# Activation tiles moved from 192 to 160 bytes over their weight tiles, modulo 256

## The edit

The 64-byte tile `fac` moves from ahead of `xres` to behind `gates`, and a pad of 32 bytes takes its place. So `xres`, `opa`, `ybuf`, `gu`, `hid` and the small tiles behind them start 32 bytes lower, and the tiles from `dist` on 32 bytes higher. The pads ahead of `xin`, `opb` and `dil` (64 bytes each) go, so that these tiles start 32 bytes lower as well; the pads ahead of `mo2`, `d_raw` and the tiles behind `pad_b` are set so that they stay where they were. `g_raw`, `g_hi` and `g_lo` stay. Activations are then 160 bytes over their weights modulo 256. `mo3` moves with `opa`, and their difference stays 0; `opa` and `dil` stand 160 over `mo2`. No instruction is changed, added or left out.

```diff
@@ -122,7 +122,7 @@
     g_lo = sb("g_lo", [P, 2, KT, 256], F32R)
     nmax = sb("nmax", [P, 2, 8])
     zsum = sb("zsum", [P, 2, 8])
-    fac = sb("fac", [P, 2, 8])
+    sb("pad_x_res", [P, HALF_LINE])
     xres = sb("xres", [P, KT, T])
@@ -159,6 +159,7 @@
     gates = sb("gates", [P, TT, 48])
+    fac = sb("fac", [P, 2, 8])
     dist = sb("dist", [P, 384])
@@ -177,12 +178,11 @@
-    sb("pad_mo2", [P, 4 * HALF_LINE], on=over)
+    sb("pad_mo2", [P, 3 * HALF_LINE], on=over)
     mo2_hi = sb("mo2_hi", [P, 4, T], F32R, on=over)
     mo2_lo = sb("mo2_lo", [P, 4, T], F32R, on=over)
     over.close()
     over = ExitStack()
-    sb("pad_xin", [P, 2 * HALF_LINE], on=over)
     xin_hi = sb("xin_hi", [P, KT, T + 64], F32R, on=over)
@@ -203,17 +203,16 @@
     over_b = ExitStack()
-    sb("pad_opb", [P, 2 * HALF_LINE], on=over_b)
     opb_hi = sb("opb_hi", [P, KT, T], F32R, on=over_b)
     opb_lo = sb("opb_lo", [P, KT, T], F32R, on=over_b)
-    sb("pad_d", [P, 2 * HALF_LINE], on=over_b)
+    sb("pad_d", [P, 3 * HALF_LINE], on=over_b)
     d_raw = sb("d_raw", [P, 2, 2, D], on=over_b)
@@ -203,17 +203,16 @@
-    sb("pad_b", [P, 4096 + 4 * HALF_LINE], on=over_b)
+    sb("pad_b", [P, 4096 + 3 * HALF_LINE], on=over_b)
@@ -236,7 +235,6 @@
-    sb("pad_dil", [P, 2 * HALF_LINE], on=over_b)
     dil_hi = sb("dil_hi", [P, 4, T], F32R, on=over_b)
@@ -252,7 +250,7 @@
-    sb("over_b_extent", [P, 12288 + 4 * HALF_LINE])
+    sb("over_b_extent", [P, 12288 + 3 * HALF_LINE])
```

## What the kernel has to compute

```python
def first_block(x, ...):
    for layer in range(DEPTH):              # layer 0: short convolution, layer 1: sparse attention
        h = h + mixer(rms_norm(h, norm))
        h = h + swiglu(rms_norm(h, f_norm[layer]), f_w_gu[layer], f_w_down[layer])
    return rms_norm(h, final_norm)

def swiglu(h, w_gu, w_down):                # hidden width 2816
    g, u = jnp.split(h @ w_gu, 2, axis=-1)
    return (jax.nn.silu(g) * u) @ w_down

def second_block(x, c, ...):
    h = modulate(rms_norm_2(x, g_mix), sh_m, sc_m)
    x = x + gt_m * token_mixer(h, w_in, ..., w_out)    # dilated attention and an mLSTM
    h = modulate(rms_norm_2(x, g_ffn), sh_f, sc_f)
    x = x + gt_f * swiglu_2(h, w_gate, w_up, w_down)
    return x
```

## Where the time went without the edit

| | us |
|---|---|
| median of 3 runs | 952.3 |
| lowest, highest | 945.64, 955.9 |
| the profiled execution | 945.12 |
| its span | 943.4 |
| PE busy in it | 925.0 (98%) |
| PEld (weight loads) busy | 891.2 (94%) |
| DVE busy | 710.5 (75%) |
| ACT busy | 490.4 (52%) |

### Profiler output for the unedited kernel

How to read it: one execution, slowest core, us unless ns; L and a number is a source line. 1 busy time by engine, 2 the same in 40 slices (tenths; PEclk the granted TensorE clock), 3 DMA queues, 4 the chain that set the end, 5 groups by cost and what they waited for, 6 DMA issues and landing times.

```text
span 943.4 us, 19360 instructions
## 1 busy us (share of the span) xinstructions
PE 925.0 (98%) x7852; PEld 891.2 (94%) x7852; DVE 710.5 (75%) x1135; ACT 490.4 (52%) x717; POOL 86.9 (9%) x132
## 2 busy tenths in 40 slices
PE   8999999999999999899999999999999999999998
PEld 8999999999999987599999999999998999999997
DVE  5897877777779978968777777798976767556564
ACT  6444644444456558845444444548666664443441
POOL 7000000000000032510000000030000000000000
PEclk9999999999999999999999999999999999999999
DMA  8856768686847732056687868445535446654711
GB/s 270 281 179 235 257 199 289 226 299 218 305 158 266 259 110 90 1 185 237 221 273 237 290 222 299 132 135 179 172 99 178 161 148 228 212 189 157 234 54 46
DMA packets 129852, 186.99 MB, mean 198 GB/s; under 512 B 6400, under 2 KB 100992, under 8 KB 129792
## 3 DMA queue, kind: packets, MB, share of 16 engines
q1 hardware_dynamic: 122016, 159.69, 51.2%
q0 software_dynamic: 6912, 25.17, 7.4%
q10 hardware_dynamic: 864, 1.29, 0.4%
HBM read 185.09 MB, written 1.05 MB: 197 GB/s over the span
## 4 chain that ended last, share of the span: by engine, by line
PE 87%; DVE 4%; ACT 3%; DMA 3%; issue 1%; SPq 1%; DVEq 0%; ACTq 0%
PE ps L1928 44%; PE ps L2006 19%; PE ps L1924 13%; PE ps L1926 4%; DMA g_raw<-in_a_w_in 2%; ACT g_hi L698 1%; DMA w_v<-in_cmp_w_v 1%; PE ps L2135 1%; PE ps L2082 1%; PE ps L2200 1%; PE ps L2215 1%; DVE g_lo L1205 0%; ACT opb_hi L716 0%; SPq L535 0%; ACT e_odd L912 0%
## 5 line engine op out<-in xcount | busy, mean ns | idle before, releaser
L1928 PE MATMUL ps<-opa_hi,g_hi 128*128 128x256 f32 x864 | 221.7, 280 | 2.4 <-ACT g_hi L698 1.0
L1928 PE MATMUL ps<-opa_lo,g_hi 128*128 128x256 f32 x864 | 213.7, 277 | 0.0
L1928 PE MATMUL ps<-opa_hi,g_lo 128*128 128x256 f32 x864 | 176.2, 277 | 0.0
L1323 DVE TENSOR_TENSOR g_lo<-g_raw,g_hi 128x2048 fp32r<-128x2048 f32 x54 | 123.8, 2293 | 69.3 <-ACT g_hi L772 69.3
L1928 PEld LDWEIGHTS ps<-opa_hi,g_hi 128*128 128x128 f32 x864 | 162.4, 188 | 6.0 <-issue 3.2
L1928 PEld LDWEIGHTS ps<-opa_lo,g_hi 128*128 128x128 f32 x864 | 159.3, 188 | 0.1
L2006 PE MATMUL ps<-hid_hi,d_hi 128*128 128x256 f32 x528 | 146.4, 277 | 2.2 <-issue 2.1
L2006 PE MATMUL ps<-hid_lo,d_hi 128*128 128x256 f32 x528 | 145.9, 276 | 0.0
L2006 PE MATMUL ps<-hid_hi,d_lo 128*128 128x256 f32 x528 | 145.9, 276 | 0.0
L1205 DVE TENSOR_TENSOR g_lo<-g_raw,g_hi 128x2048 fp32r<-128x2048 f32 x54 | 123.6, 2290 | 24.8 <-ACT g_hi L698 21.1
L1928 PEld LDWEIGHTS ps<-opa_hi,g_lo 128*128 128x128 f32 x864 | 134.6, 188 | 0.0
(11 more groups left out here) (345 smaller groups left out, 1808.3 us busy)
## 6 DMA issues: line engine op xcount, KB each, us to landing
g_raw<-in_f_w_gu SPq DMA_DIRECT2D x44, 1024.0 KB, 8.8
ada_raw<-in_w_ada POOLq DMA_DIRECT2D x48, 512.0 KB, 6.7
d_raw<-in_f_w_down SPq DMA_DIRECT2D x22, 1024.0 KB, 5.1
g_raw<-in_w_in SPq DMA_DIRECT2D x14, 1024.0 KB, 8.2
g_raw<-in_w_gate SPq DMA_DIRECT2D x11, 1024.0 KB, 7.4
g_raw<-in_w_up SPq DMA_DIRECT2D x11, 1024.0 KB, 9.5
d_raw<-in_w_down SPq DMA_DIRECT2D x11, 1024.0 KB, 5.3
g_raw<-in_a_w_in SPq DMA_DIRECT2D x8, 1024.0 KB, 7.6
```

Of the source, the lines that this page charges most:

```text
L1323: dve.tensor_tensor(part_view(g_lo, g0 + r, True), raw_cols(c % 2, r % 2, True), part_view(g_hi, g0 + r, True).bitcast(F32), ALU.subtract) ...
L1928: mm = pe.matmul(pair(b)[:, a, :], wt[:, a * P:(a + 1) * P], xt, **st)
```

## On the chip

The edit cost 1.3% of the run time.

The changed kernel takes 964.18 us (median of 5 runs, 962.31 to 964.94), the kernel before 952.3 us (945.64 to 955.9). The ratio is 1.0127, with a 95% interval of 1.0087 to 1.0167: slower, by 12 us or 1.3%. The profiled execution of the changed kernel took 964.94 us with a span of 963.2 us, at a granted clock of 0.999. That is close to its median. The profiled execution of before took 945.12 us, which is 7 us under its median, so the two traces differ by more (19.8 us) than the medians do.

The account below looks back on a forecast made before the run. TensorE bounds the kernel, with four matmul lines about 755 of 943.4 us of the chain; the likeliest change of 0 us gives 951 us, range 915 to 983 us, with half the excess gone 930 and a clash 981.

Parts of the forecast that it names:

- no change: Whole kernel: the likeliest case, 160 changes nothing, 0 us, 951 us; chance 0.40 for within 1%.
- slower by over 1%: Whole kernel: the outcome of a time more than 1% above the kernel before; chance 0.26.
- the part of it over the 106.7 ns of 256 columns: FFN loops: at most 6.6 ns of each 113.3 ns matmul distance, 5.8%, could be a price of the addresses.
- The strongest way to a slower end: FFN loops: 160 makes the two reads clash and the distance rises from 113.3 to 117.9 ns, 981 us.
- differences of 0, 64 and 192 cost the same within a per cent: Trace before: 72 matmuls, 24 at 0, took 8.73 us against 8.75 at 192; 48 at 64 took 5.66 or 5.44.
- odd number of half lines of 32 bytes: Operand addresses: what sets 160 apart from differences of 0, 64 and 192, and which no row shows; no size given.
- the slower case: The four matmul lines of the chain: 4% of 755 us on top, 981 us.

## Review

### Why the prediction was wrong

The prediction was no change, 951 us, with 26% for slower by over 1%. The changed kernel took 964.18 us against 952.3 us, 1.3% more.

**The main cause.** The change put 160 bytes instead of 192 between the activations that stream and the weights that are loaded, modulo 256. At 160 TensorE needs 118.7 ns from one matmul to the next in the loops of the first two FFNs. At 192 it runs there at 113.3 ns, or in a second, slower rhythm at 117.8 ns. It is the difference that does this, not where either operand starts. With the changed layout moved up by 32 bytes as a whole, so that the activations had their old start again, the steps stayed at 5.70 us for 48 matmuls and 2.85 us for 24, and the kernel took 963.23 us. With the old layout moved down by 32 bytes as a whole the kernel took 951.36 us, the same as before (955.83 us in that comparison) within the interval of the ratio (0.9926 to 1.0012). With 160 kept everywhere but in the down products, by moving their weights alone, exactly these fell back, from 2.85 to 2.73 us for 24; the gate and up steps between them rose from 5.70 to 5.76 us, and the kernel took 960.81 us. Clock, instructions and the other engines have no part in it: the granted clock was 0.999 in both profiles, both have 7852 matmuls, and one split of a weight tile took 2292 ns on VectorE after and 2293 ns before, while TensorE's busy time rose from 925.0 to 949.5 us. Nor does the access of another engine at the same moment set the distance: in the loop of the changed kernel's first FFN (131 to 280 us) it averages 118.7 ns over the 1207 distances with VectorE or ScalarE at work and 118.5 ns over the 48 with both idle.

**What was right.** The prediction said that TensorE bounds the kernel, that the change can act only through the distance from matmul to matmul, and that the part of it over the 106.7 ns of 256 columns is what addresses could touch. All of this held: that part was 6.6 ns in the profile of before and became 12 ns. The Trainium skill, TensorE: Matmul & The Clock Gate, section Back-to-back issue gap, gives N / 2.4 + 2.5 ns for an isolated gap at the 2.4 GHz clock and says that in a stream of weight loads and matmuls the spacing is set by both operations; by its formula 256 columns would be 109.2 ns, an estimate from that page. The runs here, which are such streams, show 113.3 ns at best and 118.7 ns at 160, so the measurement decides. The strongest way to a slower end was named too, with a distance of 117.9 ns: that at 160 the two reads clash. That the distance rises is shown; that a clash is the reason is not.

**The step that failed.** The prediction held that differences of 0, 64 and 192 cost the same within a per cent, and took from this that 160 would most likely cost nothing. The rows could not carry that. They were 8.73 us for 72 matmuls of which only 24 were at a difference of 0, against 8.75 us for 72 at 192: both are 121 ns from matmul to matmul, start included, not the 113.3 ns of the loops. In the changed kernel, where 120 of these 144 matmuls stand at 160, the same two pieces read 8.72 us. A piece that reads the same at 192 and at 160 says nothing of the difference; the loops, where most of the time is, had one difference only. The single matmuls of the trace before show that neither piece was in the fast rhythm. The 72 at 192 stood 117 to 119 ns apart behind their start, and the 24 at a difference of 0 (`dil` over `mo3`) no closer. The lines are the second of these 24 and the first matmul behind them:

```profile
734.49 0.28 PE L1928 MATMUL ps<-dil_lo,mo_hi 128*128 128x256 f32 x1
...
737.23 0.28 PE L1928 MATMUL ps<-opa_hi,g_hi 128*128 128x256 f32 x1
```

That is 2.74 us for 23 distances, 119.1 ns, 5% over the 113.3 ns of the loops. The pieces of 48 matmuls with 64 between their operands took 5.66 us or more in five places and 5.44 us in one, and this 4% was passed over, though it is as large as the whole question. The runs showed in its place that 128, 160 and 224 all have 118.3 to 118.7 ns in the loops of the first two FFNs, and 192 alone 113.3 ns. That 160 is an odd number of half lines of 32 bytes, which the prediction took for its only peculiarity, is not what costs: at 128, an even number, the kernel took 967.21 us.

**The size.** For the slower case the prediction put 4% on 755 us of the chain, 30 us, 981 us in all. The measured rise was 12 us, for two reasons. The price did not fall on all matmuls: between the two profiles the first two FFNs lost 6.5 and 6.1 us, everything else together 7.2 us, and in the third FFN the steps with 258 columns even went from 5.80 to 5.76 us while the down steps went from 2.73 to 2.82, 2.85 and 2.88 us by turns. And 192 gives 113.3 ns only part of the time. In a second profile of the kernel before, the first FFN ran at 5.44 and 2.72 us, the second at 5.65 and 2.83 us, and it took 175.9 instead of 171.2 us. In the old layout moved down by 32 bytes the stream changed over inside the second FFN, at 478 us, from 5.44 to 5.65 us and did not come back in that FFN. In the 25 executions of before on one chip the times went from 944.27 to 960.51 us at a granted clock of 0.997 to 1.0, in 10 of the changed layout moved up from 960.38 to 964.66 us at the same clocks.

Three profiles at 192 show what the rhythm costs: 945.12 us with the fast one in both FFNs, 949.56 us with the slower one in the second, 955.07 us (the layout moved down) with the slower one in nearly all of both. A whole FFN in the slower rhythm costs about 5 us (175.9 against 170.8 us for the first, 175.9 against 171.2 us for the second). So the prediction's trace, with 113.3 ns in both FFNs, flattered the kernel before, whose median is 952.3 us. It also matters for where the loss lies. Against that trace the first two FFNs lose 12.6 of 19.8 us. Against the execution of 955.07 us, the layout moved up with 160 throughout (profiled at 964.61 us) loses only 3.4 us in them and 6.2 us elsewhere, 9.6 us in all. How the 12 us between the medians divide is not known, as no profile of the kernel before in an execution over 950 us was kept, and whether the two rhythms account for the whole spread was not shown.

**Why 192 is different** stays open. What is shown is that the effect hangs on how the two SBUF reads of TensorE itself, the weight load and the stream, lie to each other, since moving both together changes nothing and moving one alone does. The Trainium skill, SBUF — State Buffer, section Who interferes with whom, lists these two as independent read ports. In this case they are not independent in time: 32 bytes between their addresses made 5.4 ns per matmul against the fast rhythm, 0.9 ns against the slower one. No run shows what in the memory they share, whether the pattern repeats every 256 bytes or every 128, what makes the stream fall from 113.3 to 117.8 ns, or why 24 down matmuls at 192 cost the neighbouring steps at 160 0.06 us more.

### What to carry to other kernels

Where weight loads and streams follow one another without a gap, the difference of their SBUF addresses modulo 256 is a parameter to be timed: here 192 was worth 0.9 to 1.6% against 128 and 160, by padding alone (that 256 and not 128 is the period was not shown), and any edit that adds or removes a small tile ahead of the operands changes it unseen. Judge "this variant costs the same" only from pieces that run at the rhythm of the loops that matter, and check against the median whether the profiled execution is a typical one: 113.3 or 117.8 ns in the same loop is the first thing to look for.

### What the runs showed of the hardware

- The distance from matmul to matmul for 256 columns of fp32r, in the loops of the first two FFNs: 118.7 ns at a difference of 128 and 160, 118.3 ns at 224, 113.3 or 117.8 ns at 192, all at a granted clock of 0.998 to 1.0.
- The two rhythms at 192 are held over whole stages: the loops stay in one of them for some 40 steps, and both can occur in one execution. They are not the clock: the profiles with 113.3 ns alone and with both have granted clocks of 0.999 and 0.998 to 0.999.
- With roles exchanged and the streamed weights 64 over the loaded activations, the same two distances occur, 117.8 ns in five steps and 113.3 ns in one; at 96 it is 119.8 to 120.0 ns.
- With 258 columns the order is another: 120.8 ns at 192, 120.0 ns at 160 and 224, and 122.1 and 120.0 ns by turns at 128.
